# Reordering VectorE's bias steps and the latents' squares, and filling two TensorE waits with products of ones, in a two-layer block on 8 cores

### Which function is being tuned?

```python
mod = jax.nn.silu(c) @ ada_w + ada_b
shift, scale, gate = jnp.split(mod, 3, axis=-1)
h = _rms_norm(x, norm_g) * (1.0 + scale[:, None, :]) + shift[:, None, :]
proj = h @ w_in
cuts = np.cumsum([COL_DIFF_Q, COL_DIFF_K, COL_DIFF_V, COL_MLA_CQ, COL_MLA_CKV, COL_MLA_KR])
dq, dk, dv, cq, ckv, kr, g = jnp.split(proj, [int(v) for v in cuts], axis=-1)
...
cos, sin = jnp.cos(ang), jnp.sin(ang)
q_m = (_rms_norm(cq, mla_q_a_norm) @ w_uq).reshape(B, S, MLA_HEADS, MLA_QK_DIM)
...
ckv_n = _rms_norm(ckv, mla_kv_a_norm)
k_nope = (ckv_n @ w_uk).reshape(B, S, MLA_HEADS, MLA_NOPE_DIM)
v_m = (ckv_n @ w_uv).reshape(B, S, MLA_HEADS, MLA_V_DIM)
...
bucket = _t5_bucket(positions[:, None, :] - qpos[:, :, None])
bias = jnp.transpose(rel_bias[bucket], (0, 3, 1, 2)).astype(jnp.float32)
```

### What was edited?

On TensorE, `clock_held` makes products of a 128x128 tile of ones into a bank whose next product overwrites it: 7 of them ahead of the latents' chunk, and 9 between the modulation products 6 and 7. The wait for the fifth bias evacuation moves ahead of these. On VectorE, steps 104 to 127 come before the latents' squares; the squares come ahead of the small operations on masks and lambda; the low half 4 lies between steps 111 and 112. On ScalarE, the three copies of the transposed latents come before the sines, which wait for the angles.

```diff
+        def clock_held(b, count):
+
+            for _ in range(count):
+                pe.matmul(bank[b][:, 0:P], ones[:, :], ones[:, :], start=True, stop=True, skip_group_check=True)
+
...
             elif (i, j) == (0, 2):
+                pe.wait_ge(s("bias_evacuated"), EARLY_BIAS)
                 for a in (6, 7):
                     pe.wait_ge(s("h1_lo"), 2)
                     modulation(a)
+                    if a == 6:
+                        clock_held(B[0]["banks"][j], 9)
                 modulation_columns(2)
-                pe.wait_ge(s("bias_evacuated"), EARLY_BIAS)
...
+        clock_held(B[0]["banks"][0], 7)
         gemm(B[0], H1h, H1l, ready=(s("h1_lo"), 0), before_bank=beside_latents)
...
+                for f in range(3):
+                    act.wait_ge(s("trl"), f + 1)
+                    act.activation(latT[:, f, :], bank[f][:, :], ACT.Copy,
+                                   scale=col("qa", f) if f < 2 else col("kva")).then_inc(s("latT_ready"), 1)
                 for i in range(BIAS_RING):
                     act.wait_ge(s(f"bias_stored{i}"), 16 * (N_BIAS // BIAS_RING))
                 act.wait_ge(s("angles"), 1)
                 act.activation(sinb[:, :, :], red[:, :].rearrange("p (t n) -> p t n", n=32), ACT.Sin)
                 act.activation(cosb[:, :, :], ang[:, :].rearrange("p (t n) -> p t n", n=32), ACT.Sin).then_inc(s("angles"), 1)
-                for f in range(3):
...
         lo_upto(3)
-        dve_steps(88, 104)
+        dve_steps(88, 112)
         lo_upto(4)
+        dve_steps(112, 128)
+
...
+        dve.wait_ge(freed["act"], B[0]["free_at"])
+        cq3, ck3 = latent[:, :, 0:MQR], latent[:, :, MQR:MQR + MKVR]
+        squares_of(cq3, sq_d[:, :, 0:MQR], 0)
+        squares_of(ck3, sq_d[:, :, 0:MKVR], 4)
+        line.then(dve.tensor_scalar(stat[:, 0:4], stat[:, 0:4], MKVR / MQR, None, ALU.mult))
+        mean_squares(0, 8, MKVR)
         dve.wait_ge(s("later_loaded"), 16)
...
-        dve.wait_ge(freed["act"], B[0]["free_at"])
-        cq3, ck3 = latent[:, :, 0:MQR], latent[:, :, MQR:MQR + MKVR]
-        squares_of(cq3, sq_d[:, :, 0:MQR], 0)
-        squares_of(ck3, sq_d[:, :, 0:MKVR], 4)
-        line.then(dve.tensor_scalar(stat[:, 0:4], stat[:, 0:4], MKVR / MQR, None, ALU.mult))
-        mean_squares(0, 8, MKVR)
-        dve_steps(104, 112)
         rsqrt()
         line.mark(dve.tensor_tensor(cq3, cq3, bc(rstd[:, 0:4], 4, MQR), ALU.mult))
         line.mark(dve.tensor_tensor(ck3, ck3, bc(rstd[:, 4:8], 4, MKVR), ALU.mult))
         line.settle()
         dve.engine_nop().then_inc(s("normed"), 1)
-        dve_steps(112, 128)
         lo_upto(5)
```

More of the change, by code:

```diff
@@ L1619, in _ @@
                 act.activation(cosb[:, :, :], ang[:, :].rearrange("p (t n) -> p t n", n=32), ACT.Sin).then_inc(s("angles"), 1)
-                for f in range(3):
-                    act.wait_ge(s("trl"), f + 1)
-                    act.activation(latT[:, f, :], bank[f][:, :], ACT.Copy,
-                                   scale=col("qa", f) if f < 2 else col("kva")).then_inc(s("latT_ready"), 1)
             elif c["name"] == "k":
@@ L2033, in _, with squares_of, mean_squares @@
         lo_upto(3)
-        dve_steps(88, 104)
+        dve_steps(88, 112)
         lo_upto(4)
+        dve_steps(112, 128)
+        def squares_of(src, scratch, at0):
+            n = src.shape[1]
+            line.then(dve.tensor_tensor(scratch, src, src, ALU.mult))
+            line.then(dve.reduce_sum(stat[:, at0:at0 + n], scratch, AX))
+        def mean_squares(at0, n, width):
+            dve.tensor_scalar(stat[:, at0:at0 + n], stat[:, at0:at0 + n], 1.0 / width, EPS, ALU.mult, ALU.add
+                              ).then_inc(s("ms_ready"), 1)
+        dve.wait_ge(freed["act"], B[0]["free_at"])
[4 more added lines that the diff above has]
+        mean_squares(0, 8, MKVR)
         dve.wait_ge(s("later_loaded"), 16)
@@ L2048, in _ @@
         dve.reduce_sum(lam[:, 0:2], lam_t[:, :].rearrange("p (a b) -> p a b", a=2), AX).then_inc(s("lam"), 1)
[L2050 to L2058, removed]
         def rope(x1, x2):
```

### What did one profiled run look like?

One profiled execution on the slowest core, in us unless ns is written; L12 is line 12 of the kernel. 1 busy time (PEld: TensorE's weight loads), 2 busy tenths in 40 slices (PEclk: granted clock), 3 DMA queues, 4 the chain that ended last, 5 costly groups with the idle time before them and its releaser, 6 DMA issues.

```text
span 761.6 us, 9376 instructions; the slowest of 8 cores (755.0 to 761.6 us)
## 1 busy us (share of the span) xinstructions
PE 703.2 (92%) x3820; PEld 430.1 (56%) x3820; DVE 339.0 (45%) x652; ACT 226.5 (30%) x405; POOL 175.9 (23%) x87
## 2 busy tenths in 40 slices
PE   1889979999999999999998899999999999899975
PEld 0456647777886565575756565555566666543321
DVE  5776976332976668964234314011502018720000
ACT  3524313233117566661102332000110126611000
POOL 2503710220038994300223222022220000000000
PEclk9979989999999999999999999999999999999998
DMA  8998422311330441009823759768795699999994
GB/s 259 315 300 265 130 83 71 110 55 56 110 112 4 136 137 44 15 3 302 303 82 130 223 195 290 244 207 272 240 317 211 218 300 334 339 335 335 342 330 144
DMA packets 52764, 150.36 MB, mean 197 GB/s; under 512 B 3945, under 2 KB 5481, under 8 KB 52722
## 3 DMA queue, kind: packets, MB, share of 16 engines
q1 hardware_dynamic: 44480, 134.63, 53.9%
q10 hardware_dynamic: 8242, 15.15, 6.3%
HBM read 145.03 MB, written 4.46 MB: 196 GB/s over the span
## 4 chain that ended last, share of the span: by engine, by line
PE 75%; issue 11%; DVE 7%; DMA 3%; ACT 3%; ACTq 1%; SPq 0%; POOLq 0%; POOL 0%; DVEq 0%
PE psum L767 34%; PE psum L1099 10%; PE psum L835 3%; PE psum L998 3%; DMA raw<-in_ada_w 2%; PE psum L1302 2%; PE psum L1042 2%; PE psum L990 2%; PE psum L974 2%; PE psum L965 2%; PE psum L1282 2%; PE psum L973 1%; DVE AM L2197 1%; PE psum L1329 1%; PE psum L1111 1%
## 5 line engine op out<-in xcount | busy, mean ns | idle before, releaser
L673 POOL TENSOR_TENSOR rstd<-stat,neg_half 128x1 f32<-128x1 f32 (+5 forms) x17 | 29.9, 1758 | 376.4 <-DVE stat L2057 221.4
L767 PE MATMUL psum<-w_hi,h_hi 128*128 128x512 f32 (+1 forms) x256 | 106.5, 416 | 4.2 <-DVE h_lo L2019 4.2
L767 PE MATMUL psum<-w_hi,h_lo 128*128 128x512 f32 (+1 forms) x256 | 102.0, 398 | 0.0
L767 PE MATMUL psum<-w_lo,h_hi 128*128 128x512 f32 (+1 forms) x256 | 101.8, 398 | 0.0
L662 POOL TENSOR_TENSOR w_lo<-raw,w_hi 128x2048 fp32r<-128x2048 f32 x11 | 50.2, 4562 | 130.1 <-DVE w_hi L1919 130.1
L767 PEld LDWEIGHTS psum<-w_hi,h_hi 128*128 128x128 f32 x256 | 49.4, 193 | 26.2 <-issue 14.2
L767 PEld LDWEIGHTS psum<-w_hi,h_lo 128*128 128x128 f32 x256 | 49.5, 194 | 10.5 <-issue 1.0
L767 PEld LDWEIGHTS psum<-w_lo,h_hi 128*128 128x128 f32 x256 | 49.4, 193 | 10.8
L1990 DVE TENSOR_SCALAR steps<-keys,thr 128x512 bf16<-128x512 f32 x112 | 51.3, 535 | 2.4 <-PE psum L835 2.4
L1903 DVE TENSOR_TENSOR w_lo<-raw,w_hi 128x2048 fp32r<-128x2048 f32 (+1 forms) x12 | 26.9, 2245 | 52.6 <-ACT w_hi L1505 52.6
L1099 PE MATMUL psum<-raw,h_own 128*64 128x512 f32 x208 | 49.2, 602 | 0.0
(11 more groups left out here) (463 smaller groups left out, 1249.0 us busy)
## 6 DMA issues: line engine op xcount, KB each, us to landing
raw<-in_w_in SPq DMA_DIRECT2D x43, 1024.0 KB, 8.8
raw<-in_ada_w SPq DMA_DIRECT2D x12, 1024.0 KB, 15.3
raw<-in_w_out SPq DMA_DIRECT2D x7, 1024.0 KB, 7.4
slot_pe<-in_w_in SPq DMA_DIRECT2D x7, 1024.0 KB, 10.3
bias_scratch<-bias_out ACTq DMA_DIRECT2D x16, 256.0 KB, 3.1
raw<-in_w_sc_proj SPq DMA_DIRECT2D x4, 1024.0 KB, 9.6
bias<-bias_scratch ACTq DMA_DIRECT2D x12, 256.0 KB, 3.0
slot_h_end<-in_w_in SPq DMA_DIRECT2D x3, 1024.0 KB, 10.3
```

The costliest lines, as they stand in the source:

```text
L673: pool.tensor_tensor(rstd[:, a:a + n], stat[:, a:a + n], neg_half[:, 0:n], ALU.pow).then_inc(s("rstd_ready"), 1)
L767: last = pe.matmul(out, lhs, rhs, start=(i == 0 and k == 0 and a == 0), stop=(i == c["halves"] - 1 and k == HK - 1 and a == 2))
```

### How long did it take before?

| what | value |
|---|---|
| profiled execution | 763.49 us, its span 761.6 us on the slowest core |
| timed runs | 763.86, 807.39 and 855.93 us |
| spans of the 8 cores | 755.0 to 761.6 us |
| TensorE busy | 703.2 us, 92% of the span |
| VectorE, ScalarE, GpSimd busy | 45%, 30%, 23% |
| mean granted clock of TensorE, slowest core | 0.983 |
| granted clock of 54 to 57 us and of 103 to 106 us | 0.50 and 0.50 |
| granted clock of 85 to 100 us and of 109 to 115 us | 1.00 |
| TensorE's wait for the low rows, ending at 38.88 us | 3.65 us |
| TensorE's wait for the last modulation weights, ending at 51.97 us | 2.48 us |

### Faster or slower?

Change in run time: -1.4%.

The changed kernel takes 0.9861 of the time of the kernel before (95% interval 0.9831 to 0.989); its four timed runs lie between 752.81 and 754.71 us, with a median of 754.37 us. The profiled execution took 752.81 us, against 763.49 us before: 10.7 us less. The kernel before had timed runs of 763.86 and 765.56 us, and two of 807 and 856 us in which one die ran at a lower clock; these two stand in no comparison here.

The account below looks back on a forecast made before the run. The prediction took TensorE to bound the kernel where the change acts, its matmul chain filling most of 26 to 165 us. 8.1 - 1 + 2 = about 9 us off the profiled 763.5 us gave 754.5 us, range 749 to 763 us.

Parts of the forecast that it names:

- The forecast for this term: TensorE's wait before the bias product at 101.66 us: making steps 104 to 111 before the latents' squares saves 8.1 us.
- two thirds wait and one third clock: Around the bias product at 101.66 us: 5.5 us of wait, plus 1.3 and 1.3 us from half clock behind it.
- the deduction of 1 us: Normed latents, with squares moved back: ready near 110 us, TensorE wants them at 112; just fits, 1 us taken off.
- The copies ahead of the sines: ScalarE: copying the transposed latents before the sines removes a wait for the angles, so the normed latents' timing just fits.
- the prologue counted at 2 us: Matmuls at 55.08 us and column products: held clock saves 3 us, counted as 2 since idle time may lower it.
- the first 7 products save nothing by themselves: Prologue: first ones products gain nothing alone, as the last modulation weights land at 51.83 us whatever TensorE did before.
- the second set: Prologue: these ones bridge the wait for the last modulation weights; the 12 matmuls take 2.65 instead of 4.62 us.
- Waits on weights near the end: End of the kernel: later waits on weights may keep some of the gain of about 9 us; no size given.

### Why the prediction came close in the time, and which of its steps failed

**The main cause.** The gain of 10.7 us is first of all the new order on VectorE. Before, small operations (2.8 us) and the latents' squares (4.2 us) stood ahead of the steps that TensorE needed for its next bias products; TensorE stood 5.5 us for them, on all eight cores, and worked on at half clock behind that. With the steps first, the stretch from the bank ahead of that wait to the latents' transposes takes 16.03 us instead of 24.18, 8.15 us less. With the new order and no products of ones at all, the kernel took 0.989 of the time before (0.9848 to 0.9933), about 8.4 us. The forecast for this term was 8.1 us (5.5 for the wait, 1.3 and 1.3 for the clock), and its size and mechanism were right. It named the squares alone as the cause of the wait; the small operations ahead of them were the other part, and moving only the squares was not tried.

**Wait or clock.** The forecast split this term into two thirds wait and one third clock. With the order left as before and the wait filled with 22 products of ones, the bias products behind it took 1.48 instead of 2.75 us and the kernel gained about 2.1 us (ratio 0.9972, 0.9953 to 0.9992): holding the clock alone gives about a quarter, and the wait is the rest.

**The step that failed: the deduction of 1 us.** The step was: the normed latents come near 110 us, TensorE wants them at 112; this just fits, so 1 us is taken off. Nothing was lost there, and the term measured 0. Both moved earlier with the prologue, to 106.5 and 109.37 us, and TensorE did not wait: there is 2.8 us of room. The forecast's own 110 and 112 left 2 us of room, so the 1 us had no wait behind it. That VectorE's own work moves along when TensorE is earlier was shown by the kernel before with the products of ones but the old order: its wait of 5.5 us was not longer.

**The copies ahead of the sines.** The forecast says that moving them removes a wait for the angles. More exactly, the move keeps a new wait from arising: in the kernel before, ScalarE waited for the angles but TensorE did not wait for the copies. With the new order and the sines put back first, TensorE stood 2.70 us ahead of k on every core, the matmuls behind that ran partly at half clock on six of the eight, and the ratio was 0.9911 instead of 0.9861. The reorder thus needs this move; without it a quarter to a third of the gain goes.

**The second step that failed: the prologue counted at 2 us.** The forecast says that the first 7 products save nothing by themselves, since the last modulation weights land when they land, and that the second set holds the clock. Without the 7 the ratio was 0.9845 (0.9812 to 0.9878), no worse. The reason given holds on three cores only, which still wait for weights then (on the slowest 1.25 and 0.41 us); on the other five there is no such wait and TensorE comes later, yet none of them came out slower than the slowest core, so this part of the reason is not shown. Without the 9 behind them the 12 matmuls near 55 us took 3.82 to 4.69 us on six cores, and the ratio was 0.989 (0.985 to 0.993). These intervals overlap; it is the rows that show what the 9 do. There the mechanism was right and the size was off: 3 us by the rows was cut to 2 for a clock that might fall after all. It fell on no core of the changed kernel (2.55 or 2.56 us on all eight), and the term measured 2.8 us. The kernel before with both sets of ones and nothing else gained about 2.5 us (ratio 0.9968, 0.9944 to 0.9992).

**Together.** 8.1 - 1 + 2 = 9 us was forecast, 8.15 + 0 + 2.8 = 10.95 us is what the chain shows and 10.7 us what the whole execution shows. Waits on weights near the end kept little: on the slowest cores TensorE's waits for the two last weight matrices sum to 7.6 us before and 8.2 us after. Measured like with like, profiled execution against profiled execution, 754.5 us was 1.7 us too high. That it meets the median of the four runs, 754.37 us, is luck: both failed terms were too small by about 1 us each, and the other three runs happen to lie 1.5 to 1.9 us above the profiled one.

**The clock.** Where ones stand in the wait the granted clock is 1.00 (54 to 57 us of the changed kernel); where none stand it is 0.50 (the same stretch before). The Trainium skill, page "TensorE: Matmul & The Clock Gate", section "Part 1: The HAM clock gate", says that a monitor sets TensorE's clock by how busy it has been recently, and that it has one of two levels. These two rows agree.

### What carries over to other kernels?

When TensorE waits on an in-order engine, list what that engine does ahead of the awaited item and ask which of it has a later reader; move that behind, and then check the next reader of the moved work and the engine after it (here ScalarE's copies behind the sines, 2.7 us). A wait that can't be removed costs its length and, where the clock falls, the half clock behind it; products of ones buy back only the second, and what they buy has to be read at the next wait, as a load may swallow it: of the two sets here one was worth 2.8 us by the chain and for the other no gain could be seen.

### What did the runs show that was not expected?

- **The length of a wait does not say whether the clock falls.** With the new order and the sines first, all eight cores waited 2.7 us at the same place; six ran a part of the next 24 matmuls at half clock (7.2 to 8.7 us) and two kept 1.00 (5.9 us). In the kernel before, 2.48 us on the slowest core was followed by 0.50 and 1.35 us on another core too, while a third, with 1.77 us, stayed at 1.00. With the new order and no ones, one core waited 1.73 and 1.53 us and kept its clock where the seven others took 4.0 to 4.7 us for the same 12 matmuls. What decides it, these runs leave open. The Trainium skill, same page and section, says of the start of a kernel that the number of matmuls at the low clock differs between runs of one kernel; the spread between cores of one run here is of that kind.

The windows of the slowest core, one of the two that kept their clock, in the kernel with the sines first (columns: window, length, busy us of PE, PEld, DVE, ACT, POOL, granted clock, DMA share, GB/s):

```profile
115.00:118.00 3.00, 0.38 (x2) 0.00 (x0) 1.99 (x9) 2.21 (x6) 0.00 (x0) 1.00 0.35 135
118.00:121.00 3.00, 2.92 (x13) 2.38 (x14) 0.00 (x0) 3.00 (x6) 0.00 (x0) 1.00 0.00 0
```

- **The price of the ones products.** Seven took 1.83 us and nine 2.28 us in the changed kernel, 4.1 us for all 16; I had counted some 3.4 us.
- **The chips differ by more than the change's parts.** The same kernel before had lowest times of 766.47, 762.62 and 763.86 us on three chips, up to 3.9 us apart; a part worth 2.5 us shows only in a ratio on one chip.
